# Recurrent mixers of a hybrid decoder: where key transposes, state updates, outputs and two evacuations stand among the projection pieces

### What is the reference?

```python
def hgrn2_segment(q, k, v, logf, S, chunk):
...
    def step(S, inp):
        qc, kc, vc, gc = inp
        bc = jnp.cumsum(gc, axis=2)
        o = jnp.einsum('bhtd,bhde->bhte', qc * jnp.exp(bc), S)
        rel = jnp.where(causal[:, :, None], bc[:, :, :, None, :] - bc[:, :, None, :, :], -jnp.inf)
        a = jnp.einsum('bhtd,bhsd,bhtsd->bhts', qc, kc, jnp.exp(rel))
        o = o + jnp.einsum('bhts,bhse->bhte', a, vc)
        last = bc[:, :, -1:, :]
        S = jnp.exp(last[:, :, 0, :, None]) * S + jnp.einsum('bhsd,bhse->bhde', kc * jnp.exp(last - bc), vc)
        return S, o
...
def mlstm_segment(q, k, v, ig, lf, C, n, m, chunk):
...
        w = jnp.exp(dmat - mt[..., None]) * jnp.einsum('bhtd,bhsd->bhts', qc, kc)
        wi = jnp.exp(inter - mt)
        num = wi[..., None] * jnp.einsum('bhtd,bhde->bhte', qc, C) + jnp.einsum('bhts,bhse->bhte', w, vc)
        den = wi * jnp.einsum('bhtd,bhd->bht', qc, n) + w.sum(axis=-1)
        hc = num / jnp.maximum(jnp.abs(den), jnp.exp(-mt))[..., None]
...
def rec_mixer(h, segments, S_a, C_b, n_b, m_b, w_in, b_gates, lb, g_a, g_b):
...
    qa, fa, ia, ga, qb, kb, vb, ob, gt = split_cols(h @ w_in, REC_COLS)
    f = lbh + (1.0 - lbh) * jax.nn.sigmoid(heads(fa, H_A))
    logf_a, k_a = jnp.log(f), 1.0 - f
...
    y_a = rms_norm(jnp.concatenate(outs_a, axis=1), g_a) * jax.nn.silu(heads(ga, H_A))
    y_b = rms_norm(jnp.concatenate(outs_b, axis=1), g_b) * jax.nn.sigmoid(heads(ob, H_B))
```

### What does the change do?

On TensorE, the key transposes stand after piece 11 instead of 10. The state updates stand in the middle and after pieces 12 to 14 instead of 11 to 13. The three groups of outputs of unit u stand in the next unit: in the middle of and after piece 0 and in the middle of piece 1; before, they stood in the middle of and after piece 14 and behind it. The y transposes stand after piece 2 instead of 1. The mLSTM row spreads stand after pieces 2 to 4 instead of 1 to 3 and the scores after 5 instead of 4, and the wait for the unit's sigmoid moves from the first spread to the scores. On ScalarE, the evacuations of pieces 0 and 1 stand in the previous unit's last block: one after the first output copy, one after the square root, both ahead of the new unit's sigmoids. Their wait for VectorE is split: pieces 0 to 5 wait for the unit's last reading of queries and keys, pieces 6 and later for the end of its norm. The operations and their sizes are the same.

```diff
--- before.py
+++ after.py
@@ -944,35 +944,37 @@
             for u in range(NU):
 
 
-                steps = {(11 + n // 2, n % 2): (update, n) for n in range(len(UG))}
-                steps[(14, 0)], steps[(14, 1)] = (outputs, 0), (outputs, 1)
+                steps = {(12 + n // 2, n % 2): (update, u, n) for n in range(len(UG))}
+                if u:
+                    for n, at_piece in enumerate(((0, 0), (0, 1), (1, 0))):
+                        steps[at_piece] = (outputs, u - 1, n)
 
                 def piece(i, after):
                     if (i, after) in steps:
-                        f, n = steps[(i, after)]
-                        f(u, n)
+                        f, unit, n = steps[(i, after)]
+                        f(unit, n)
 
                 for i in range(NG):
                     if u + 1 < NU:
                         project(u + 1, i, lambda: piece(i, 0))
                     else:
                         piece(i, 0)
-                    if u and i == 1:
+                    if u and i == 2:
                         turn_y(u - 1)
                     if u < H and 3 <= i <= 3 + LEVELS:
                         if i == 3:
                             pe.wait_ge(acts, u + 1)
                         level(u, i - 3)
-                    if u >= H and 1 <= i <= 3:
-                        if i == 1:
-                            pe.wait_ge(acts, u + 1)
-                        spread_rows(u - H, i - 1)
-                    if u >= H and i == 4:
+                    if u >= H and 2 <= i <= 4:
+                        spread_rows(u - H, i - 2)
+                    if u >= H and i == 5:
+                        pe.wait_ge(acts, u + 1)
                         scores(u)
-                    if i == 10:
+                    if i == 11:
                         turn_k(u)
                     piece(i, 1)
-                outputs(u, 2)
+            for n in range(len(OG)):
+                outputs(NU - 1, n)
             turn_y(NU - 1)
 
         @block.scalar
@@ -990,6 +992,8 @@
 
                 g = NG * u + i
                 if i == 0 and u >= 2:
+                    act.wait_ge(khx_ready, u - 1)
+                if i == 6 and u >= 2:
                     act.wait_ge(dve_unit, u - 1)
                 act.wait_ge(proj_done, g + 1)
                 if i < 6:
@@ -1020,7 +1024,7 @@
                 else:
                     nc.scalar.activation(sq[:], g, ACT.Sigmoid).then_inc(acts, 1)
                 for i in range(NG):
-                    if u + 1 < NU:
+                    if u + 1 < NU and (i >= 2 or u == 0):
                         evacuate(u + 1, i)
                     if u < H:
                         if i == 1:
@@ -1035,19 +1039,19 @@
                             act.wait_ge(wm_ready, u + 1)
                             nc.scalar.activation(dd[:, 1, :], dd[:, 1, :], ACT.Exp).then_inc(w_ready, 1)
                     else:
-                        if 1 <= i <= 3:
-                            t0, tw = CH[i - 1]
-                            act.wait_ge(bc_done, 3 * h + i)
+                        if 2 <= i <= 4:
+                            t0, tw = CH[i - 2]
+                            act.wait_ge(bc_done, 3 * h + i - 1)
                             nc.scalar.activation(e1[:, t0:t0 + tw], ps_a[:, 1].rearrange("p a b -> p (a b)")[:, 0:tw],
                                                  ACT.Copy).then_inc(bc_a, 1)
-                        if i == 4:
+                        if i == 5:
                             act.wait_ge(bc_d, 3 * h + 3)
                             for m in range(NT):
                                 r = rows_of(m)
                                 e = nc.scalar.activation(dd[0:r, 0, m * P:m * P + r], dd[0:r, 0, m * P:m * P + r],
                                                          ACT.Exp, bias=cols[0:r, m, 0, h:h + 1])
                             e.then_inc(wm_ready, 1)
-                    if i == 10:
+                    if i == 11:
                         for gi, (m0, nn) in enumerate(groups):
                             act.wait_ge(kt_done, KG * u + gi + 1)
                             r = rows_of(m0)
@@ -1068,11 +1072,15 @@
                                 nc.scalar.activation(o_sb[0:LAST, NT - 1, 0:e], src[0:LAST, nn - 1, 0:e], ACT.Copy).then_inc(o_used, 1)
                             else:
                                 nc.scalar.activation(o_sb[:, m0:m0 + nn, 0:e], src[:, 0:nn, 0:e], ACT.Copy).then_inc(o_used, 1)
+                            if gi == 0 and u + 2 < NU:
+                                evacuate(u + 2, 0)
                         act.wait_ge(g_ready, u + 1)
                         act.wait_ge(o_used, len(OG) * (u + 1))
                         nc.scalar.activation(sq[:], o_sb[:, :, 0:P], ACT.Square).then_inc(sq_ready, 1)
                         act.wait_ge(std_in, u + 1)
                         nc.scalar.activation(st[:, 2, :], st[:, 1, :], ACT.Sqrt).then_inc(std_out, 1)
+                        if u + 2 < NU:
+                            evacuate(u + 2, 1)
                         for gi, (m0, nn) in enumerate(groups):
                             act.wait_ge(yt_done, KG * u + gi + 1)
                             r = rows_of(m0)
```

### What does the profiler show before the change?

How to read it: one execution, slowest core, us unless ns; L and a number is a source line. 1 busy time by engine, 2 the same in 40 slices (tenths; PEclk the granted TensorE clock), 3 DMA queues, 4 the chain that set the end, 5 groups by cost and what they waited for, 6 DMA issues and landing times. The chain is left out here.

```text
span 3920.0 us, 51832 instructions
## 1 busy us (share of the span) xinstructions
PE 3437.7 (88%) x18171; PEld 2812.6 (72%) x18171; DVE 1920.0 (49%) x3309; ACT 1151.1 (29%) x2082; POOL 964.0 (25%) x922
## 2 busy tenths in 40 slices
PE   4988989986889999999799767885898799999998
PEld 2766766664789999888677623553366699999786
DVE  3244451222655555354444656899224655554343
ACT  3222122222511111143322245673354311111232
POOL 0000000001433444333111231121343344443332
PEclk7988999995989999999899866896898899999999
DMA  3101101101511111255221114463434311111454
GB/s 88 33 23 33 33 24 38 39 12 52 182 50 46 43 48 43 85 159 156 95 71 47 30 45 146 136 222 112 133 98 152 113 43 48 43 43 40 141 167 137
DMA packets 156853, 318.40 MB, mean 81 GB/s; under 512 B 24757, under 2 KB 77030, under 8 KB 156666
## 3 DMA queue, kind: packets, MB, share of 16 engines
q1 hardware_dynamic: 132218, 261.22, 21.2%
q0 software_dynamic: 16384, 44.06, 3.5%
q10 hardware_dynamic: 8064, 10.77, 0.9%
HBM read 287.49 MB, written 28.47 MB: 81 GB/s over the span
## 5 line engine op out<-in xcount | busy, mean ns | idle before, releaser
L57 PE MATMUL f_ps<-h,up_w 128*128 128x384 f32 (+1 forms) x2112 | 689.8, 327 | 5.8 <-PEq L244 5.8
L58 PE MATMUL f_ps<-h,up_w 128*128 128x384 f32 (+1 forms) x2112 | 687.7, 326 | 0.0
L59 PE MATMUL f_ps<-h,up_w 128*128 128x384 f32 (+1 forms) x2112 | 685.9, 325 | 0.0
L57 PEld LDWEIGHTS f_ps<-h,up_w 128*128 128x128 f32 x2112 | 397.9, 188 | 6.1 <-issue 6.1
L58 PEld LDWEIGHTS f_ps<-h,up_w 128*128 128x128 f32 x2112 | 398.7, 189 | 0.0
L59 PEld LDWEIGHTS f_ps<-h,up_w 128*128 128x128 f32 x2112 | 398.2, 189 | 0.0
L1348 POOL TENSOR_TENSOR up_w<-up_w,f_one 128x1024 fp32r<-128x1024 f32 x84 | 201.5, 2398 | 561.5 <-PE f_ps L59 561.5
L57 PE MATMUL d_psy<-d_w,d_l 128*128 128x512 f32 x780 | 304.0, 390 | 0.0
L59 PE MATMUL d_psy<-d_w,d_l 128*128 128x512 f32 x780 | 303.5, 389 | 0.0
L58 PE MATMUL d_psy<-d_w,d_l 128*128 128x512 f32 x780 | 303.5, 389 | 0.0
L817 PE MATMUL r_psp<-h_t,r_w 128*128 128x384 f32 (+1 forms) x768 | 255.8, 493 | 30.0 <-ACT r_q L999 20.7
(11 more groups left out here) (461 smaller groups left out, 6398.3 us busy)
## 6 DMA issues: line engine op xcount, KB each, us to landing
up_w<-in_w_up SPq DMA_DIRECT2D x88, 512.0 KB, 3.5
down_stage<-in_w_down SPq DMA_DIRECT2D x68, 512.0 KB, 3.7
d_w<-in_w_down SPq DMA_DIRECT2D x64, 512.0 KB, 3.7
r_w<-in_w_rec SPq DMA_DIRECT2D x16, 1024.0 KB, 5.7
a_ring<-in_pool_ck POOLq DMA_DIRECT2D x64, 256.0 KB, 4.6
a_ring<-in_pool_ck SPq DMA_DIRECT2D x64, 256.0 KB, 4.5
a_ring<-in_pool_cv SPq DMA_DIRECT2D x64, 256.0 KB, 4.5
a_ring<-in_pool_cv POOLq DMA_DIRECT2D x64, 256.0 KB, 4.7
```

What stands on the lines that cost most here:

```text
L57: pe.matmul(out, lhs[0], rhs[0], start=first, stop=False)
L58: pe.matmul(out, lhs[0], rhs[1], start=False, stop=False)
L59: return pe.matmul(out, lhs[1], rhs[0], start=False, stop=last)
```

### What were the times without the change?

| what | value |
| --- | --- |
| time, median of 3 | 3921.81 us |
| time, lowest and highest | 3919.21 and 3923.44 us |
| span of the profiled execution | 3920.0 us |
| TensorE matmuls busy (PE) | 3437.7 us, 88% |
| VectorE busy (DVE) | 1920.0 us, 49% |
| ScalarE busy (ACT) | 1151.1 us, 29% |
| GpSimd busy (POOL) | 964.0 us, 25% |
| 200 to 300 us: PE busy, granted clock | 83.72 us, 0.90 |
| 600 to 700 us: PE busy, granted clock | 89.61 us, 0.95 |
| 800 to 900 us: PE busy, granted clock | 81.17 us, 0.88 |

### What was predicted before the run?

TensorE was taken to set the pace in the recurrent mixers, its work unchanged, so only idle gaps and the half clock behind them move: 20 + 2 + 24 + 6 - 10 = 42 us less, 3880 us, range 3866 to 3896.

### Faster or slower?

The kernel now needs 0.9% less time.

| | median | lowest to highest |
| --- | --- | --- |
| before | 3920.51 us (4 runs) | 3918.75 to 3923.44 us |
| changed | 3884.39 us (4 runs) | 3881.83 to 3889.96 us |

The ratio is 0.991, with a 95% interval of 0.9899 to 0.9922: the median is 36.1 us lower. In the profiled executions (spans of 3920.0 and 3888.3 us) the first matmul of the output projection, the stage behind the mixers, starts at 960.8 us before and at 920.2 us after, 40.6 us earlier. The rest of the span is 2959.2 us before and 2968.1 us after: 8.9 us of the gain are lost, in this execution, in stages that the change doesn't touch. Those stages vary: in the profiles of all the other runs shown here they take 2951.4 to 2960.3 us, and the 2951.4 us are another execution of the changed kernel. So the mixers' end of one profile and the median of several runs needn't differ by the same amount.

A forecast was written before the change was run, and what follows sets the result against it.

The forecast's parts named there:

- transposes, outputs: HGRN key transposes gain 6 us a unit, 24 us over four units; the outputs lose their two waits, 6 us.
- the longer stall: Ahead of level 0 in HGRN units 1 to 3: a loss of 3 to 4 us each, about 10.
- mLSTM units 4 to 6: The three mLSTM units with projections: 2.8 + 3 + 1.6, less some 1.2 us in two, about 20 us in all.
- mLSTM unit 7, to the output projection: The last mLSTM unit gains about 2 us.
- A projection piece covers the wait ahead of the key transposes.: Four HGRN units: about 3.6 us of wait and 3 us of slow clock go, 6 us a unit, 24 us.
- HGRN units 1 to 3 get a longer wait.: Ahead of level 0, 9.5 us stay idle, where TensorE idled 6.88 us before.
- The half clock follows that wait as before.: Slow clock follows the 9.5 us wait ahead of level 0 in HGRN units 1 to 3, as before.
- mLSTM units: the row spread no longer waits for the sigmoid.: The 2.79 us sigmoid wait ahead of the mLSTM row spread goes; some 1.2 us of new wait comes in two units.
- The rival in the prediction: Longer stall ahead of level 0 and remaining gaps halve the clock, to about 3925 us; within 0.2% got 0.05.

### Why was the prediction right in its sum, and where its terms were off?

The prediction gave 3880 us, from 3866 to 3896, and 0.93 for faster; the kernel took 3884.4 us, 36.1 us less than before. The mechanism was as forecast: TensorE sets the pace of the recurrent mixers, its work is unchanged, and the time comes from gaps and from the slow work (at half the clock) behind them. In the profiles the mixers end 40.6 us earlier, against a forecast sum of 42 us: 24.9 us less idle time and 15.7 us less busy time for the same matmuls. Up to 0.8 us of this was there before the first moved instruction. That the sum came so close is in part luck: its terms were off by up to 4 us, both ways.

**The main cause.** Waits and slow clock go at two places: ahead of the HGRN key transposes, where a projection piece now covers the wait, and ahead of the mLSTM row spread, which no longer waits for the sigmoid. Without these two moves there is no gain. With the key transposes and state updates alone put back to their old places the kernel took 3905.5 us, 21.1 us more; with the mLSTM sigmoid wait alone put back ahead of the row spread 3902.4 us, 18.0 us more; with both back 3922.3 us, as long as the kernel before (ratio 1.0006, 0.9997 to 1.0016), and TensorE's idle time in the mixers was 127.0 us again (127.3 us before, 102.4 us after). So outputs among the next unit's projections and the two early evacuations give nothing without those two moves. The idle times of that kernel say why: against the kernel before, TensorE waits 9.9 us less ahead of the outputs (13.5 to 3.6 us), but 7.0 us more ahead of the levels than it did ahead of the projection (20.7 to 27.7 us) and 3.2 us more ahead of the y transposes (27.5 to 30.7 us). Together with the two moves they do count: with the outputs together behind their own unit's last piece, the first early evacuation behind the square root and the updates left late, the kernel took 3899.1 us, so 14.7 of the 36.1 us were lost. And with the y transposes behind piece 2, piece 0 must be evacuated ahead of them, or TensorE and ScalarE would wait for each other; that follows from the program's order and wasn't tried.

Point by point, in the two profiles, from the last output product of one unit to that of the next. Three half pieces of projection (7.9 us) that stood behind the outputs now stand ahead of them, and are taken off:

| part | forecast gain | measured gain |
| --- | --- | --- |
| HGRN unit 0: transposes, outputs | 7.5 us | 7.1 us, up to 0.8 us of it from ahead of the moved work |
| HGRN units 1 to 3: transposes, outputs, less the longer stall | 12.5 us | 10.1 us |
| mLSTM units 4 to 6 | 20 us | 9.4 (unit 4) + 8.0 (units 5 and 6) = 17.4 us |
| mLSTM unit 7, to the output projection | 2 us | 6.0 us |

- *A projection piece covers the wait ahead of the key transposes.* Right in the wait: it fell from 5.03 us to 1.39 us, and the rest was forecast at 1.4 us. Too large in the clock: the forecast let all the slow work behind it go, 3 us a unit. In the profile of the changed kernel the half projection behind the transposes still took 3.62, 3.37, 3.58 and 3.41 us in units 0 to 3, where 1.89 us is full speed and 3.62 us stood before (unit 0). The 1.39 us, with two waits of 0.69 us between the transposes behind them, were still followed by the half clock there. Another execution of the same kernel had 1.89 us at that place in unit 0 and 3.36 us in unit 1, so this is no fixed cost either. The two terms, 3.6 and 3 us, also add up to 6.6 us, where the forecast counted 6 us a unit; that slip of 2.4 us over four units hid part of the miss.
- *HGRN units 1 to 3 get a longer wait.* Right: 9.5 us were forecast and 9.69, 8.00 and 8.40 us came, where 6.88 us stood before. The early evacuations help nothing here, since level 0 waits for the chain of sigmoids, logarithm, scan and exponentials. It is the longest single wait left in the mixers. In units 2 and 3 the piece ahead of it ran slowly (7.12 and 7.06 us instead of 5.43 us), and the wait was shorter by 1.69 and 1.29 us: slow work in front of a wait for another engine's chain cost next to nothing here.
- *The half clock follows that wait as before.* Right: in unit 1 level 0 takes 3.75 us instead of 1.95 us and the next piece 6.55 us instead of 5.43 us, 2.9 us in all. Before, the two pieces behind the wait of 6.88 us took 12.32 us, where 9.7 us is usual, 2.6 us more. With filler matmuls in the wait, level 0 took 2.02 us and the piece 5.33 us at a granted clock of 1.00. It wasn't a gain to add up: in that kernel the mLSTM units, which had no filler, took 13.2 us more, and the total was 3887.1 us, no better than 3884.4 us.
- *mLSTM units: the row spread no longer waits for the sigmoid.* The sigmoid wait of 2.79 us went, as forecast, and the new wait ahead of the y transposes is 1.38 us (forecast 1.2 us). The forecast left out the slow work behind the new one: in units 5 and 6 the next projection took 7.1 us instead of 5.4 us.
- *Unit 7, forecast at 2 us,* was undersized by 4 us. There TensorE has no projections to fill with, and of the 6.0 us only 1.6 us are idle time. Before, its key transposes ran at half clock (1.12 us for four); after, they ran at full clock (0.66 us), and so did its last two groups of outputs.

The shortfall of units 0 to 6 (0.4 + 2.4 + 2.6 = 5.4 us) and unit 7's 4.0 us nearly cancel, which is why the sum is closer than its terms. The rival in the prediction, that a longer stall and the remaining short gaps still halve the clock and eat the sum (3925 us), was real in kind: the half projections behind the four key transposes still cost 6.4 us more than at full speed and the projections of units 5 and 6 3.4 us. That is far from eating 42 us.

Level 0 took 3.75 us or more behind each of its three stalls (9.69, 8.00 and 8.40 us) in the changed kernel, against 1.95 us for the next level. By the Trainium skill ("TensorE: Matmul & The Clock Gate", section "HAM oscillation — how this bites in real kernels"), a kernel whose matmuls wait long again and again starts cold behind every such wait; the trace agrees. In the short stretches read here the granted clock was 0.50 (278.2 to 284 us in the changed kernel) or 1.00 (278.5 to 283 us with filler ahead of level 0). The same page of the Trainium skill (Part 1, "What's actually happening") names a cold state of 1.2 GHz and a warm one of 2.4 GHz, and these two values fit them.

What stays open: why TensorE pays the half clock behind one gap and not behind an equal one, and why the mLSTM units were slower in kernels whose edits left their waits alone. The single run of 3869.3 us, 51.2 us below the kernel before, lies outside the interval of the difference, 30.6 to 39.6 us (0.78% to 1.01% of 3920.5 us). Its span is 20.7 us shorter than that of the profiled execution of the changed kernel, 4.0 us of it in the mixers and 16.7 us in the stages behind them. So the interval from four runs is narrower than what executions of this kernel can differ by.

### What carries over to other kernels?

Where one engine, which works in program order, sets the pace and its work doesn't change, list each of its waits with what ends it, and ask for each move how much independent work is left in front of the next chain: a piece put in one gap (here ahead of the key transposes, 5.03 to 1.39 us) is missing in another (ahead of level 0, 6.88 to 9.69 us). A wait belongs as late as its result is needed: the row spread needed no sigmoid, and moving one wait to the scores was worth 18.0 us. Undo the parts one at a time and together: here the outputs among the next unit's projections were worth nothing without the two other moves, and 14.7 us beside them.

### What did the runs show of the hardware?

Equal gaps needn't cost the same. Behind a wait of 1.39 us and the key transposes, the half projection took 3.62 us in one execution of the changed kernel (granted clock 0.50 from 220 to 226 us) and 1.89 us in another (1.00 in the same stretch):

```profile
220.00:226.00 6.00, 5.31 (x18) 4.23 (x17) 1.63 (x2) 0.87 (x2) 0.00 (x0) 0.50 0.00 0
```

```profile
220.00:226.00 6.00, 5.37 (x30) 4.62 (x31) 2.54 (x5) 1.05 (x3) 0.00 (x0) 1.00 0.00 0
```

It isn't a matter of the execution alone: in the second one the half projections of units 1 to 3 took 3.36, 3.44 and 3.37 us behind the same wait.

Much of it repeats, though. The HGRN units (from the first values piece to the last output product of unit 3) took 462.3 us in the changed kernel and 462.2 us in the one that differs only in the mLSTM units' wait for the sigmoid, and the mLSTM units (from there to the output projection) took 338.72 and 338.65 us in the two executions of the changed kernel.

An edit that fills one gap may be followed by slow work at places that it doesn't touch: with filler matmuls in the stalls ahead of level 0 of HGRN units 1 to 3, the mLSTM units took 351.9 us, and the mixers ended 9.7 us later, though the three filled stalls were down to 2.59, 2.59 and 2.94 us. The two equal executions above make it likely that the filler caused this, but one profile doesn't show it.
